# Sample taps in two halves, later squares and pooling products, shift copies by quarters, and a tail in token rows

### What does this kernel compute?

```python
def hybrid_layer(x, ...):
    h = rmsnorm(x, norm1_g)
    proj = jnp.einsum('btd,de->bte', h, w_in)              # 2048 -> 4352
    y_pool, new_pool = multiscale_pool(st_pool, u_pool, pos0, pool_w, pool_scale)
    c_b, new_sconv = causal_dwconv(st_sconv, gate_c * h_b, sconv_w)
    y_sconv = gate_b * c_b
    v = glu_a * jax.nn.sigmoid(glu_g)
    c_c, new_cconv = causal_dwconv(st_cconv, v, cconv_w)   # 31 taps
    y_cconv = jax.nn.silu(rmsnorm(c_c + cconv_b, cconv_norm_g))
    mix = jnp.concatenate([y_pool, y_sconv, y_cconv], axis=-1)
    x = x + jnp.einsum('btd,de->bte', mix, w_out)
    h2 = rmsnorm(x, norm2_g)
    up_c, new_ffn = causal_dwconv(st_ffn, jnp.einsum('btd,df->btf', h2, w_up), ffn_conv_w)
    act = jax.nn.silu(up_c[..., :D_FF]) * up_c[..., D_FF:]
    return x + jnp.einsum('btf,fd->btd', act, w_down), ...
...
y_prompt = rmsnorm(xp, final_norm_g)
y_sample = rmsnorm(xs, final_norm_g)
```

### Which lines change?

The sample taps of a round are recorded in two halves: 0 to 15 after the round's value product, 16 to 30 after the next round's gate. The square for the Conformer norm moves to two gates later. The shift copies are tracked as four quarters of each slot, so no copy waits for another. In the short convolution and the pooling groups the product is recorded ahead of the clearing of the first columns, and the pooling product is put off by one more chunk. The last down group of the second layer is no longer run by channel tiles: the residual is transposed into PSUM for 128 tokens at a time, the six down products are added to it there with the weights as full rows (loaded during the group before into the memory of `hT`), and the norm is taken on the token rows, which are then stored. The norm's gain comes as an input of 128 equal rows.

```diff
--- before.py
+++ after.py
@@ -321,10 +320,18 @@
...
         return mixR[:, m * T:(m + 1) * T]
 
     def slres(m):
-        return [("m", m)]
+        return [("m", m)] if m < 12 else [("m", m, t) for t in range(4)]
 
     def ccf(i):
         return mixF[:, i * T:(i + 1) * T]
+
+    LASTF = FG[-1]
+
+    def wl(k):
+        return hT[:, 2 * k:2 * k + 2, :].rearrange("p a b -> p (a b)")[:, 0:D]
+
+    def wlres(k):
+        return [("h", 2 * k), ("h", 2 * k + 1)]
 
     def ccres(i):
         return [("m", 2 * i), ("m", 2 * i + 1)]
...
@@ -635,8 +642,7 @@
                 for t in range(4):
                     S.op("sp", lambda e, j=j, t=t: e.dma_start(
                         out=XS[j][32 * t:32 * t + 32, :], in_=Ebf[32 * j:32 * j + 32, t:t + XL]),
-                        reads=Eb.part(0, VT_P) + (slres(12 + j) if i == 0 and t else []),
-                        writes=[("m", 12 + j, t)] + (slres(12 + j) if i == 0 and not t else []), dma=True)
+                        reads=Eb.part(0, VT_P), writes=[("m", 12 + j, t)], dma=True)
 
         def cconv_pe(i, l=l, csum=csum):
             psn = next_ps()
@@ -648,20 +654,22 @@
                         S.op("pe", lambda e, c0=c0, n=n, q=q, j=j: e.matmul(
                             ps[32 * j:32 * j + 32, c0:c0 + n], lhsT=wt[:, 8 * j + q, :],
                             rhs=XS[j][:, 4 * q + c0:4 * q + c0 + n], start=(q == 0), stop=(q == 7)),
-                            reads=slres(2 * i) + slres(12 + j) + [("m", 12 + j, t) for t in range(4)], writes=[psn])
+                            reads=slres(2 * i) + slres(12 + j), writes=[psn])
             act(ccf(i)[:, 0:NP], ps[:, 0:NP], AF.Identity, [psn, "vecs"], ccres(i), bias=V(("cb", l), i))
 
-        def cconv_sample(i, Eb, l=l, csum=csum):
+        def cconv_sample(i, Eb, t0, t1, l=l):
             dst = ccf(i)[:, NP:T]
-            dres = [("ccs", i)]
-            for t in range(31):
+            dres = [("ccs", i)] + (slres(2 * i + 1) if t0 == 0 else [])
+            for t in range(t0, t1):
                 src = Eb.ap[:, VS + t * 16: VS + t * 16 + NS]
                 w = V(("cw", l, t), i)
                 if t == 0:
                     dve_ts(dst, src, w, Eb.part(VS, VS + 608) + ["vecs"], dres, s2=V(("cb", l), i), op1=ALU.add)
                 else:
                     dve_stt(dst, src, w, dst, Eb.part(VS, VS + 608) + ["vecs"] + dres, dres)
-            csum.add(ccf(i), ccres(i) + dres)
+
+        def cconv_sq(i, csum=csum):
+            csum.add(ccf(i), ccres(i) + [("ccs", i)])
 
         for b in E[:2]:
             zero(b.ap[:, 0:16], b.res)
@@ -683,6 +691,10 @@
                 mul_r(sg.ap, ps[:, 0:T], 0, T, psn, sg.res)
             act(sg.ap, sg.ap, AF.Sigmoid, sg.res, sg.res)
             dve_tt(sg.ap, sg.ap, R0[:], ALU.mult, sg.res + ["R0"], sg.res)
+            if i > 0:
+                cconv_sample(i - 1, E[(i - 1) % 2], 16, 31)
+            if i > 1:
+                cconv_sq(i - 2)
             psn = proj(w_in_d, l, o4 + i * 128)
             ps = PS[psn]
             vres = Eb.part(0, VT_P)
@@ -695,8 +707,8 @@
             cconv_spread(i, Eb)
             store_tail(Eb.ap[:, VT_P:VT_P + 30], 30, Eb.part(VT_P, VT_P + 30), o_cconv_p[l, :, i * 128:(i + 1) * 128])
             store_tail(Eb.ap[:, VS + 480:VS + 608], 128, Eb.part(VS, VS + 608), o_cconv_s[l, 22 * 16:30 * 16, i * 128:(i + 1) * 128])
+            cconv_sample(i, Eb, 0, 16)
             pending.append(lambda i=i: cconv_pe(i))
-            pending.append(lambda i=i, Eb=Eb: cconv_sample(i, Eb))
 
         def cc_norm_out(i, l=l):
             yt = E[2]
...
@@ -711,8 +723,8 @@
         def sconv(i, after_c=(), after_h=(), l=l):
             Eb = E[i % 2]
             g = tb[0]
+            psn = proj(w_in_d, l, o1 + D_SC + i * 128)
             zero(Eb.ap[:, 0:2], Eb.part(0, SS_OFF))
-            psn = proj(w_in_d, l, o1 + D_SC + i * 128)
             ps = PS[psn]
             pc, cres = load_state_T()
             sres = Eb.part(SS_OFF, SS_OFF + 160)
@@ -741,8 +753,8 @@
         def pool_group(g, l=l):
             kwin = (2, 4, 8, 16)[g]
             E0, E1, E2 = PE_
+            psn = proj(w_in_d, l, g * 128)
             zero(E0.ap[:, 0:P_OFF], E0.res)
-            psn = proj(w_in_d, l, g * 128)
             ps = PS[psn]
             pc, cres = load_state_T()
             act(E0.ap[:, PS_OFF:PS_OFF + 240], pc, AF.Copy, cres, E0.res)
@@ -779,11 +791,11 @@
                                                               start=True, stop=True),
                          reads=["poolw"] + dr, writes=[psn2])
                 act(d, ps2[:, 0:T], AF.Copy, [psn2, "vecs"], dr, scale=V(("psc", l), g))
-            deferred.append(pool_mm)
-
-        sconv(0, after_h=pending[:])
+            deferred.append(lambda: deferred.append(pool_mm))
+
+        sconv(0, after_c=[lambda: cconv_sample(5, E[1], 16, 31), lambda: cconv_sq(4)], after_h=pending[:])
         pending.clear()
-        sconv(1, after_h=[lambda: deferred.append(lambda: csum.finish(tb[1].ap, tb[1].res, 1.0 / D_CC))])
+        sconv(1, after_c=[lambda: cconv_sq(5)], after_h=[lambda: deferred.append(lambda: csum.finish(tb[1].ap, tb[1].res, 1.0 / D_CC))])
         pool_group(3)
         sconv(2, after_c=[lambda: cc_norm_out(0)], after_h=[lambda: cc_norm_out(1)])
         pool_group(2)
@@ -871,11 +883,18 @@
                             out=dsp[q], in_=oP3[32 * q + 30:32 * q + 32, side * 4:side * 4 + 4, :]),
                             reads=oPX.res, dma=True)
 
+        def last_weights(k):
+
+            r0 = (LASTF[0] + k) * 128
+            S.op("pool", lambda e: e.dma_start(out=wl(k), in_=w_down_d[DEPTH - 1, r0:r0 + 128, :]), writes=wlres(k), dma=True)
+
         def ffn_down(g, nxt, l=l):
             f0, nf = FG[g]
-            last = g == len(FG) - 1
+            last = g == len(FG) - 1 and l + 1 < DEPTH
             ns = norm_sum() if last else None
             for dc in range(16):
+                if l == DEPTH - 1 and g == len(FG) - 2 and 5 <= dc < 5 + LASTF[1]:
+                    last_weights(dc - 5)
                 psn = chunk(w_down_d[l, f0 * 128:(f0 + nf) * 128, dc * 128:(dc + 1) * 128].rearrange("(kc p) c -> p kc c", p=128),
                             nf, range(nf), lambda k: slot((f0 + k) % 16), lambda k: slres((f0 + k) % 16))
                 add_x(psn, dc)
@@ -896,35 +915,60 @@
                 ahead.extend(mixer_states(l + 1))
                 state_load(*ahead.pop(0))
             for g in downs:
-                ffn_down(g, nxt)
+                if g < len(FG) - 1 or l + 1 < DEPTH:
+                    ffn_down(g, nxt)
 
         S.op("sp", lambda e, l=l: e.dma_start(out=o_pool_s[l, 0:7 * 16, :], in_=stp_d[l, 8 * 16:15 * 16, :]), dma=True)
         S.op("sp", lambda e, l=l: e.dma_start(out=o_cconv_s[l, 0:22 * 16, :], in_=stc_d[l, 8 * 16:30 * 16, :]), dma=True)
 
 
+
     flush_deferred()
-    pre_stats.pop().finish(R0[:], ["R0"], 1.0 / D)
-    for c in range(16):
-        dve_stt(xT[:, c, :], xT[:, c, :], V(("fng",), c), R0[:], [("x", c), "R0", "vecs"], [("x", c)], op1=ALU.mult)
-    for ti, (src, r0, n, col0) in enumerate(tiles):
+    f0, nf = LASTF
+    gB = Buf(0, D)
+    tjunk = Buf(D, 1024)
+    jb = tjunk.ap.bitcast(BF16)
+    yb = [(mixF[:, j * (T // 2):j * (T // 2) + D], [r for q in range(4) for r in slres(j + q)]) for j in (0, 12)]
+    S.op("sp", lambda e: e.dma_start(out=gB.ap, in_=fng_d), writes=gB.res, dma=True)
+    PS2 = [(pA, "pA", 0), (pB, "pB", 1)]
+    for ti, (src, r0, n, col0) in enumerate(tiles[:8] + tiles[9:] + tiles[8:9]):
         dst = yp_d if src is xp_d else ys_d
...
+        ps, psn, ck = PS2[ti % 2]
+        cres = ("pC", ck)
+        yv, yr = yb[ti % 2]
+        sa, sb_, sr = R0[:, 4 * ti:4 * ti + 1], R0[:, 4 * ti + 1:4 * ti + 2], R0[:, 4 * ti + 2:4 * ti + 3]
+
+        def bank(b, lo, hi, ps=ps, ck=ck):
+            return ps[:, b * 512 + lo:b * 512 + hi] if b < 3 else pC[:, ck * 512 + lo:ck * 512 + hi]
+
+        for dc in range(16):
+            b = dc // 4
+            S.op("pe", lambda e, b=b, dc=dc, bank=bank, n=n, col0=col0: e.matmul(
+                bank(b, (dc % 4) * 128, (dc % 4) * 128 + 128)[0:n, :], lhsT=xT[:, dc, col0:col0 + n], rhs=identF[:],
+                start=(dc % 4 == 0), stop=False, is_transpose=True, skip_group_check=True),
+                reads=[("x", dc), "identF"], writes=[psn if b < 3 else cres])
+        for k in range(nf):
+            m = (f0 + k) % 16
+            for b in range(4):
+                S.op("pe", lambda e, b=b, k=k, m=m, bank=bank, n=n, col0=col0: e.matmul(
+                    bank(b, 0, 512)[0:n, :], lhsT=slot(m)[:, col0:col0 + n], rhs=wl(k)[:, b * 512:(b + 1) * 512],
+                    start=False, stop=(k == nf - 1), skip_group_check=True),
+                    reads=slres(m) + wlres(k), writes=[psn if b < 3 else cres])
+        S.op("act", lambda e, ps=ps, n=n, sa=sa: e.activation(out=jb[0:n, 0:1536], in_=ps[0:n, 0:1536], func=AF.Square,
```

(28 more changed lines are left out.)

### What does the profiler show before the change?

How to read it: one execution, slowest core, us unless ns; L and a number is a source line. 1 busy time by engine, 2 the same in 40 slices (tenths; PEclk the granted TensorE clock), 3 DMA queues, 4 the chain that set the end, 5 groups by cost and what they waited for, 6 DMA issues and landing times.

```text
span 3308.7 us, 50814 instructions; the slowest of 8 cores (3293.9 to 3308.7 us)
## 1 busy us (share of the span) xinstructions
PE 3104.4 (94%) x19286; PEld 1658.7 (50%) x19286; DVE 1874.2 (57%) x2721; ACT 668.6 (20%) x788; POOL 472.1 (14%) x442
## 2 busy tenths in 40 slices
PE   5778999999999999999987899999999999999995
PEld 5434455555555555555443445555555555555543
DVE  4555643575376277367655654357627726735766
ACT  4111113321022022022331011332102202201212
POOL 0000111111111111111210011111111111111120
PEclk7988999999999999999998899999999999999997
DMA  7555567676776776775865456667687577668663
GB/s 164 84 77 61 62 66 68 64 73 62 73 72 60 73 74 61 70 76 57 90 90 89 56 60 68 67 64 73 60 75 73 58 74 73 65 63 80 60 76 118
DMA packets 832188, 242.43 MB, mean 73 GB/s; under 512 B 811572, under 2 KB 823212, under 8 KB 829484
## 3 DMA queue, kind: packets, MB, share of 16 engines
q0 software_dynamic: 753504, 191.13, 60.6%
q1 hardware_dynamic: 74160, 46.29, 5.5%
q10 hardware_dynamic: 4284, 1.77, 0.2%
HBM read 402.37 MB, written 17.15 MB: 127 GB/s over the span
## 4 chain that ended last, share of the span: by engine, by line
PE 85%; DVE 9%; issue 3%; DMA 1%; ACT 1%; SPq 0%; DVEq 0%; ACTq 0%
PE pA L384 41%; PE pB L384 41%; DVE sb_mix L410 4%; DVE sb_ar L399 3%; DMA sb_mix<-sb_ar 1%; ACT sb_ar L421 1%; DVE sb_xT L410 1%; PE pA L551 1%; SPq L636 0%; PE pC L501 0%; DVE sb_ar L410 0%; PE pB L918 0%; DMA sb_mix<-xp 0%; DVEq L143 0%; DVE sb_xT L560 0%
## 5 line engine op out<-in xcount | busy, mean ns | idle before, releaser
L384 PE MATMUL pA<-sb_hT,sb_wr 128*128 128x512 bf16 x5904 | 1018.4, 333 | 11.6 <-DVE sb_ar L399 4.4
L384 PE MATMUL pB<-sb_hT,sb_wr 128*128 128x512 bf16 (+1 forms) x5808 | 1000.9, 333 | 6.3 <-DVE sb_mix L399 2.5
L384 PEld LDWEIGHTS pA<-sb_hT,sb_wr 128*128 128x128 bf16 x5904 | 525.2, 99 | 482.9 <-issue 27.2
L384 PEld LDWEIGHTS pB<-sb_hT,sb_wr 128*128 128x128 bf16 x5808 | 516.3, 98 | 469.2 <-issue 20.4
L410 DVE SCALAR_TENSOR_TENSOR sb_ar<-sb_ar,sb_vecs 128x1056 f32<-128x1056 f32 x752 | 612.0, 833 | 165.9 <-ACT sb_ar L419 122.7
L419 ACT ACTIVATE sb_ar<-sb_ar,sb_vecs 128x1056 f32<-128x1056 f32 x352 | 258.5, 782 | 1259.9 <-DVE sb_ar L399 1259.9
L384 PE MATMUL pB<-sb_mix,sb_wr 128*128 128x512 bf16 (+1 forms) x2880 | 498.0, 331 | 4.2 <-DVE sb_xT L399 4.2
L384 PE MATMUL pA<-sb_mix,sb_wr 128*128 128x512 bf16 (+1 forms) x2880 | 498.0, 331 | 4.2 <-DVE sb_xT L399 4.2
L384 PEld LDWEIGHTS pB<-sb_mix,sb_wr 128*128 128x128 bf16 x2880 | 254.8, 98 | 231.9 <-issue 6.4
L384 PEld LDWEIGHTS pA<-sb_mix,sb_wr 128*128 128x128 bf16 x2880 | 254.8, 98 | 231.8 <-issue 6.2
L360 POOL DMA_DIRECT2D sb_wr<-w_up x176 | 200.9, 1141 | 1140.6 <-PE pA L384 570.3
(11 more groups left out here) (81 smaller groups left out, 881.5 us busy)
## 6 DMA issues: line engine op xcount, KB each, us to landing
sb_wr<-w_up POOLq DMA_DIRECT2D x176, 512.0 KB, 6.7
sb_wr<-w_in POOLq DMA_DIRECT2D x68, 512.0 KB, 6.6
sb_wr<-w_down POOLq DMA_DIRECT2D x96, 352.0 KB, 5.7
sb_wr<-w_out POOLq DMA_DIRECT2D x32, 512.0 KB, 6.5
sb_mix<-sb_ar SPq DMA_DIRECT2D x192, 67.8 KB, 2.0
sb_mix<-xp SPq DMA_DIRECT2D x8, 1024.0 KB, 10.6
yp<-sb_mix SPq DMA_DIRECT2D x8, 1024.0 KB, 4.6
sb_wr<-w_down POOLq DMA_DIRECT2D x32, 192.0 KB, 3.9
```

Source lines behind the costliest of these rows:

```text
L384: S.op("pe", lambda e, j=j, k=k, c0=c0, n=n: e.matmul(ps[:, c0:c0 + n], lhsT=wr[:, base + k, :], rhs=rhs_fn(k)[:, c0:c0 + n], start=(j == ...
```

### What were the times without the change?

| what | value |
|---|---|
| time, median of 3 runs (lowest, highest) | 3311.45 us (3307.9, 3316.16) |
| profiled execution, its own time | 3310.24 us |
| its span, slowest core (all cores) | 3308.7 us (3293.9 to 3308.7) |
| granted TensorE clock, mean of a core | 0.970 to 0.975 |
| busy: PE, DVE, ACT, POOL | 94%, 57%, 20%, 14% |
| granted clock in the slices from 1737 to 1902 us | 8 tenths |
| chain that ended last: PE, DVE, issue, DMA, ACT | 85%, 9%, 3%, 1%, 1% |

### Faster or slower?

Faster: a run takes 3.5% less time than it did.

The changed kernel takes 3196.09 us (median of 4 runs, 3195.21 to 3199.05) against 3311.16 us before, a ratio of 0.9653 with a 95% interval of 0.9636 to 0.9669: 115 us less.

What follows compares the result with a forecast made beforehand. The prediction took TensorE, busy 94% of the span, as the bound, so only idle stretches could be won: 80 (waits) + 10 (clock) + 29 (tail) - 5 (loads) = 114 us, about 3200 us, range 3170 to 3245.

Steps and rivals of the forecast that it cites:

- The halves: Conformer stage: taps in halves of about 7 us under two projections, square two gates later, so nothing on ScalarE waits for taps.
- so TensorE should run through: Conformer rounds: VectorE needs about 20 us a round, TensorE about 24 us, so TensorE should not wait.
- Waits won, 80 us: Conformer, shift-copy, memset and pooling-product waits of TensorE: of about 105 us, 80 counted as won.
- clock, 10 us: Conformer stage slices at 8 tenths of the clock: fewer gaps give back about 5 us in each layer, 10 us.
- Shift copies, memsets, pooling products: Copies lose their serial first pass, worth most of 12.3 us and its pB twin; later memsets and pooling products, most of 16.9.
- The tail, 29 us won and 5 lost: From 3197 us to the end: 83 us instead of 112, 29 less; six full-row weight loads on busy DMA lose 5.
- The way to no gain: Loads starve last down group 40 us, ten token tiles wait 6 us each, Conformer waits move to VectorE: near 3325 us.

### Why was the prediction right, and where its terms were off?

The forecast was 3200 us and the time is 3196.09. The main cause is the one it named: on ScalarE, which works in its recorded order, the square for the Conformer norm waited for VectorE's 31 taps, the ready tail copies waited behind it, and with them a PSUM bank that TensorE needed (69.1 us in 14 waits before, 10.4 us after). In the kernel before, with nothing but the square moved two gates later, that wait was 7.1 us and the time 3240.8 us, about 70 of the 115 us. With taps and square put back as they were, and nothing else, the changed kernel took 3272.95 us, 77 us more, and the wait was 81.8 us.

**The halves.** The forecast put the gain down to "halves of about 7 us under two different projections and the square two gates later". The first is not needed with the second: with the 31 taps in one piece and the square late the kernel took 3189.2 us, and with the halves and an early square 3194.3 us. Either frees the square from unfinished taps.

**"so TensorE should run through".** This step failed. Adding busy times, about 20 us of VectorE against 24 of TensorE, left the order out: the second half of the taps stands on VectorE ahead of the operations that empty the value product's buffer, so the buffer is freed late and the next gate product waits for it, mostly 2 to 3 us, 26.4 us in 11 waits. With the taps in one piece 3.2 us of them are left and the mixers, the two stages that hold the Conformer rounds, are 10.8 us shorter.

**Waits won, 80 us, and clock, 10 us.** The sum, 90, was close to the measured 94.2 us, but the split was not. Of the 106.3 us of old waits 94.4 went, but the waits for VectorE that free TensorE's buffers grew from 5.4 to 37.5 us, by those 26.4 us and by 11.1 us behind the pooling products; TensorE's idle time in the two mixers fell by 65.9 us. Its busy time for the same products fell by 28.2 us as the granted clock rose from 0.92 and 0.93 to 0.99, nearly three times the term. That the total came out within 1 us is in part luck: one term was too high by 14 us and the other too low by 18. The forecast priced a gap at its length and the clock only by an estimate of 5 us a layer, but a product behind a long gap also began at the lower level, 1.2 GHz. These two products of the kernel before are of one size, 48 matmuls; the first had no wait, the second stood behind the state transposes that had waited 7.93 us:

```profile
1767.27 8.17 PE L384 MATMUL pA<-sb_hT,sb_wr 128*128 128x512 bf16 x48
...
1784.42 9.83 PE L384 MATMUL pB<-sb_hT,sb_wr 128*128 128x512 bf16 x48
```

The granted clock was 0.50, which is 1.2 GHz, from 1784.4 to 1787.5 us, and 1.00 from 1788.4 us on and throughout the first product. Behind the four longest such waits of the second layer, 5.54 to 7.94 us, these products took 9.8 to 10.3 us. Behind shorter waits it went either way: in the changed kernel one of 2.44 us was followed by a product of 9.85 us, one of 2.78 us by a product of 8.17 us. The Trainium skill, "TensorE: Matmul & The Clock Gate", Part 1, says that the clock is gated by how busy the array has been; this case's trace agrees, by those durations and clocks.

**Shift copies, memsets, pooling products.** The forecast took most of 12.3 us with its pB twin, 20.3 us together, and of 16.9 us as won, and the waits did fall to 1.5 us and to nothing. What it left out are eight new waits of 1.39 us for VectorE, one behind each pooling product. With copies, memsets and pooling products put back together, and nothing else, the kernel took 23 to 30 us longer, and 36.6 us of the old waits were back.

**The tail, 29 us won and 5 lost.** It was sized well: 31.1 us won from the start of the last down group (111.7 to 80.6 us), with TensorE busy 69.67 of 71.30 us where 72 were forecast, and 9.2 us for the last tile's norm and store where 11 were. The new loads cost 5.2 us of waits (4.0 to 7.2 on the eight cores), and a product at the lower clock behind them took 4.3 instead of 2.67 us. With the old tail put back alone the last stretch took 1131.3 us against 1106.7, 24.6 us net; the forecast had 24. GpSimd's 17 weight loads of this stretch landed in the order of their issue, so a chunk of weights behind six full rows landed after 34.41 us where the median was 4.4. The longest wait, 4.54 us, has a second part that the forecast left out: from 3082 to 3086 us, while that chunk was under way, SyncE's queue, with the norm's gain rows and a copy of old states, held 78.1% of the DMA engines' time and GpSimd's queue 9.1%. The Trainium skill, "DMA: Bandwidth & Descriptors", section "Issuing engines are not separate DMA queues", says that all DMAs run on the same 16 engines and interleave; the trace agrees, by these two shares. What the wait would be without the gain's rows was not measured.

**The way to no gain.** Of its three parts only the third came, in small: the loads cost about 5 us and not 40, of the token tiles only the first waited, 1.6 us, and the waits that came up for VectorE in the Conformer rounds were 26.4 us. Its price does not add up: 40 us and ten times 6 us, less the tail's 29 us, would end near 3380 us and not 3325.

### What carries over to other kernels?

Before cutting a long run on one engine into pieces, look at what waits for it in another engine's order: one instruction that must wait holds all that is recorded behind it there, and moving it alone gave about 70 of the 115 us here. When adding up busy times says an engine will run through, check also which result stands ahead of the one that frees its buffer. And price a stall with the clock it loses: here 28 us of busy time came back beside 66 us of idle time.

### What did the runs show of the hardware?

The granted clock mattered more than expected: in the mixers the same products took 655.3 us of TensorE's busy time at a granted clock of 0.92 and 0.93, and 627.1 us at 0.99. And transposes of 32-bit data were cheap on TensorE at full clock: in the new tail the 16 of a token tile took 1.75 us, 12 in 1.31 and 4 in 0.44 us, against 5.2 us for its 24 products of 512 columns.
